# Two-layer hybrid trunk with routed experts, one core: later input turn in the expert loop, logits in one batch, result rows gathered through two buffers

### Which function is being tuned?

```python
x = x + gate1 * jnp.einsum('bsd,de->bse', mix, lw['w_out'])
h2 = (rms_norm(x, lw['norm2']) * (1 + scale2) + shift2).reshape(B * S, D_MODEL)
eid, wt = route(h2, lw['w_router'], lw['b_router'])   # 16 experts: top 1 of 4 groups, top 2 in it
...
def expert_block(args):                                # blocks of 128 tokens
    xi, e = args
    a = jnp.einsum('cd,df->cf', xi, w_gate[e])         # 1024 -> 512
    b = jnp.einsum('cd,df->cf', xi, w_up[e])
    return jnp.einsum('cf,fd->cd', jax.nn.silu(a) * b, w_down[e])
...
x = x + gate2 * y                                      # y: weighted sum of the two experts' rows
```

### Which lines change?

In the expert loop the turn of the next expert's input rows, its cast and its split move from the first half of up to the second; the first two weight splits come before the first x_low. The logits of all tiles are made after the last turn of h2, in bank 0, and the output product uses four banks. The first modulation group of the next layer moves to another area, its bias load waits for the last sum of squares, and ScalarE and VectorE wait for its stores ahead of the expert loop. The gathered rows have two buffers instead of five, so that a gather of tile 2 or later waits until the combine of two tiles before is done; the two gathers of a tile have separate semaphores. The rows of gate2 are loaded after all expert results are stored, ahead of the gathers. Where n_over is zero GpSimd issues two small transfers in place of two semaphore increments.

```diff
@@ -394,7 +394,8 @@
         y_out = [signal(f"y_out{b}", 16 * NB2 // 2, 16) for b in range(2)]
         w0_a = signal("y1_weighted", NT)
         g2_in = signal("gate2_in", 32)
-        yy_in = [signal(f"y_rows{t}_in", 32) for t in range(NT)]
+        y1_in = [signal(f"y1_in{b}", 16 * (3 if b == 0 else 2)) for b in range(2)]
+        y2_in = [signal(f"y2_in{b}", 16 * (3 if b == 0 else 2)) for b in range(2)]
         cb_v = signal("combined", NT)
         fin_out = sem("fin_out")
 
@@ -571,8 +572,8 @@
         def mod_area(l, g):
 
             if g == 0:
-                return ((w_(11264, 512), w_(11776, 512)) if l == 0 else
-                        (branch[:, 6528:7040], branch[:, 7040:7552]))
+                c = 11264 if l == 0 else 13312
+                return w_(c, 512), w_(c + 512, 512)
             c = 8 * T + 512 + 1024 * (g - 1)
             return branch[:, c:c + 512], branch[:, c + 512:c + 1024]
 
@@ -582,9 +583,9 @@
         hd = [w_(13312 + 512 * b, 512) for b in range(2)]
         hdT = [w_(14336 + 512 * b, 512) for b in range(2)]
         yb = [w_(15360 + D * b, D) for b in range(2)]
-        y1 = [w_(5120 + D * t, D) for t in range(NT)]
-        y2 = [w_(12288 + D * t, D) for t in range(NT)]
-        gate2 = w_(10240, 2 * D).rearrange("p (s d) -> p s d", s=2)
+        y1 = [w_(11264 + 2 * D * b, D) for b in range(2)]
+        y2 = [w_(11264 + 2 * D * b + D, D) for b in range(2)]
+        gate2 = w_(15360, 2 * D).rearrange("p (s d) -> p s d", s=2)
         exb = [w_(10240 + D * b, D) for b in range(2)]
         ehd = w_(16384, FF)
         eyb = [branch[:, D * b:D * (b + 1)] for b in range(2)]
@@ -610,7 +611,7 @@
         r_le = take(branch, OVER * NE).rearrange("p (b e) -> p b e", b=OVER)
         r_eo = take(branch, OVER)
         r_mod = [take(branch, NT) for _ in range(2)]
-        assert at[0] <= 6528, at[0]
+        assert at[0] <= 12 * T, at[0]
 
         def flat(a):
             return a.rearrange("p a b -> p (a b)")
@@ -963,32 +964,26 @@
                                          h2[:, tt, k * P:(k + 1) * P], ident)
                     i.then_inc(h2_p.sem, 1)
 
-                def logits(tt):
-                    if tt == 0:
-                        pe.wait_ge(const_in, 32)
-                    w(pe, h2_a, l, tt + 1)
-                    w(pe, h2_q, l, tt + 1)
-                    for k in range(KD):
-                        i = mm(ps[:, 3, tt * NE:(tt + 1) * NE], h2T[:, k, tok(tt)], w_rt[:, k * NE:(k + 1) * NE], k, KD)
-                    if tt == NT - 1:
-                        i.then_inc(lo_p.sem, 1)
-
                 for tt in range(NT):
                     for half in range(2):
                         q = 2 * tt + half
                         wt = loaded(f"out{half}")
-                        if q >= 3:
-                            w(pe, x_v, l, q - 2)
+                        if q >= 4:
+                            w(pe, x_v, l, q - 3)
                         for k in range(KD):
-                            i = mm(bank(q % 3), mixT[:, k, tok(tt)], wt[:, k * 512:(k + 1) * 512], k, KD)
+                            i = mm(bank(q % 4), mixT[:, k, tok(tt)], wt[:, k * 512:(k + 1) * 512], k, KD)
                         i.then_inc(w_p.sem, 1)
                     if tt >= 1:
                         turn_h2(tt - 1)
-                    if tt >= 2:
-                        logits(tt - 2)
-                logits(NT - 2)
                 turn_h2(NT - 1)
-                logits(NT - 1)
+
+                pe.wait_ge(const_in, 32)
+                w(pe, h2_a, l, NT)
+                w(pe, h2_q, l, NT)
+                for tt in range(NT):
+                    for k in range(KD):
+                        i = mm(ps[:, 0, tt * NE:(tt + 1) * NE], h2T[:, k, tok(tt)], w_rt[:, k * NE:(k + 1) * NE], k, KD)
+                i.then_inc(lo_p.sem, 1)
 
                 if l + 1 < LAYERS:
                     mod_group(l + 1, 0, 4)
@@ -1083,7 +1078,7 @@
                 for n, (kind, e, h) in enumerate(turns):
                     if kind == "gate" and h == 1 and e >= 1:
                         turn_hidden(e - 1)
-                    if kind == "up" and h == 0 and e + 1 < NE:
+                    if kind == "up" and h == 1 and e + 1 < NE:
                         turn_rows(e + 1)
                     if kind == "down" and h == 0 and e == NE - 1:
                         turn_hidden(e)
@@ -1326,7 +1321,7 @@
                         take_h2(tt - 1)
                 take_h2(NT - 1)
                 w(act, lo_p, l, 1)
-                A(flat(r_sc), bank(3, NT * NE), ACT.Sigmoid).then_inc(sc_a.sem, 1)
+                A(flat(r_sc), bank(0, NT * NE), ACT.Sigmoid).then_inc(sc_a.sem, 1)
                 if l + 1 < LAYERS:
                     take_mods(l + 1, 0, 4)
                 def pair(j, n0):
@@ -1378,6 +1373,8 @@
                 for n in range(HIGH):
                     cast(n)
                 w(act, tk_v, l, 1)
+                if l + 1 < LAYERS:
+                    act.wait_ge(mod_st, 64 * (NGRP * (l + 1) + 1))
                 rows_high(0)
                 for n, (kind, e, h) in enumerate(turns):
                     if kind == "gate" and h == 1:
@@ -1419,8 +1416,8 @@
                     w(act, y_out[b], l, 16 * NB2 // 2)
 
                 def weigh(tt):
-                    w(act, yy_in[tt], l, 32)
-                    A(y1[tt], y1[tt], ACT.Copy, scale=r_wn[0][:, tt:tt + 1]).then_inc(w0_a.sem, 1)
+                    w(act, y1_in[tt % 2], l, 16 * (tt // 2 + 1))
+                    A(y1[tt % 2], y1[tt % 2], ACT.Copy, scale=r_wn[0][:, tt:tt + 1]).then_inc(w0_a.sem, 1)
 
                 weigh(0)
                 for tt in range(NT):
@@ -1685,7 +1682,7 @@
                         w(V, w_p, l, q + 1)
                         if q >= 1:
                             w(V, x_v, l, q)
-                        step.do(TT(out=out_tmp, in0=bank(q % 3), in1=gate1[:, cond_of(tt), cs], op=ALU.mult))
+                        step.do(TT(out=out_tmp, in0=bank(q % 4), in1=gate1[:, cond_of(tt), cs], op=ALU.mult))
                         TT(out=xh[:, tt, cs], in0=xh[:, tt, cs], in1=out_tmp, op=ALU.add).then_inc(x_v.sem, 1)
 
                 def norm_mid(tt):
@@ -1812,6 +1809,8 @@
                 V.tensor_copy(slots_u[:, 0:NTAB], ps[:, 2, 0:NTAB]).then_inc(tk_v.sem, 1)
                 w(V, de_v, l, 1)
                 w(V, tk_v, l, 1)
+                if l + 1 < LAYERS:
+                    V.wait_ge(mod_st, 64 * (NGRP * (l + 1) + 1))
 
                 def pair(j, n0):
                     for b in range(2):
@@ -1838,15 +1837,17 @@
                     w(V, eq_a, l, e + 1)
                     TT(out=eh_low, in0=bank(4), in1=eh_high.bitcast(F32), op=ALU.subtract).then_inc(eq_v.sem, 1)
 
+                for n in range(2):
+                    low(n)
                 rows_low(0)
-                for n in range(HIGH - 1):
+                for n in range(2, HIGH - 1):
                     low(n)
                 for n, (kind, e, h) in enumerate(turns):
                     if kind == "gate" and h == 1 and e >= 1:
                         hidden_low(e - 1)
-                    if kind == "up" and h == 0 and e + 1 < NE:
-                        rows_low(e + 1)
                     if kind == "up" and h == 1:
+                        if e + 1 < NE:
+                            rows_low(e + 1)
                         w(V, es_a, l, e + 1)
                         w(V, eh_p, l, n + 1)
                         TT(out=ehd, in0=ehd, in1=bank(3), op=ALU.mult).then_inc(ed_v.sem, 1)
@@ -1866,11 +1867,13 @@
                 w(V, g2_in, l, 32)
                 w(V, y_p, l, 2 * NB2)
                 for tt in range(NT):
+                    b = tt % 2
                     w(V, w0_a, l, tt + 1)
-                    step.do(STT(out=y1[tt], in0=y2[tt], scalar=r_wn[1][:, tt:tt + 1], in1=y1[tt], op0=ALU.mult,
+                    w(V, y2_in[b], l, 16 * (tt // 2 + 1))
+                    step.do(STT(out=y1[b], in0=y2[b], scalar=r_wn[1][:, tt:tt + 1], in1=y1[b], op0=ALU.mult,
                                 op1=ALU.add))
-                    step.do(TT(out=y1[tt], in0=y1[tt], in1=gate2[:, cond_of(tt), :], op=ALU.mult))
-                    TT(out=xr[:, tt, :], in0=xh[:, tt, :], in1=y1[tt], op=ALU.add).then_inc(cb_v.sem, 1)
+                    step.do(TT(out=y1[b], in0=y1[b], in1=gate2[:, cond_of(tt), :], op=ALU.mult))
+                    TT(out=xr[:, tt, :], in0=xh[:, tt, :], in1=y1[b], op=ALU.add).then_inc(cb_v.sem, 1)
                     if l + 1 < LAYERS and tt >= 1:
                         norm_in(l + 1, tt - 1)
                 if l + 1 < LAYERS:
@@ -2016,6 +2019,7 @@
                     w(G, h2_v, l, tt + 1)
                     G.dma_start(h2_dram[tok(tt), :], h2[:, tt, :]).then_inc(h2_out.sem, 16)
                 if l + 1 < LAYERS:
+                    w(G, ssq2, l, NT)
                     load_bias(l + 1, 0)
                 w(G, lo_p, l, 1)
                 if l + 1 < LAYERS:
@@ -2057,34 +2061,33 @@
```

(25 more changed lines are left out.)

### What does the profiler show before the change?

The page is one execution under the profiler, slowest core; times in us unless marked ns, Lnnn a source line. Parts: engine busy times, 40 slices in busy tenths (PEclk is TensorE's granted clock), DMA queues, the critical chain, the costliest instruction groups (busy, mean ns, idle before and its releaser), DMA issues.

```text
span 2483.4 us, 25328 instructions
## 1 busy us (share of the span) xinstructions
PE 2189.6 (88%) x10527; PEld 1654.5 (67%) x10527; DVE 1194.3 (48%) x1490; ACT 811.9 (33%) x998; POOL 241.3 (10%) x200
## 2 busy tenths in 40 slices
PE   1999989899999969999759999997999996799992
PEld 0587765388886547777637766645888844677771
DVE  0293234232322468887556622524223235788883
ACT  1123423010000137777432244211000012577771
POOL 2132010100000020000021301002000000100002
PEclk9999989999999969999979998998999996899996
DMA  7225330211124369999641334011021133799983
GB/s 267 88 88 203 136 145 1 102 52 68 35 102 153 110 233 373 381 381 377 244 168 68 131 122 158 9 68 51 35 102 68 54 125 119 277 378 386 381 338 144
DMA packets 113877, 417.13 MB, mean 168 GB/s; under 512 B 7768, under 2 KB 9928, under 8 KB 89056
## 3 DMA queue, kind: packets, MB, share of 16 engines
q1 hardware_dynamic: 89056, 329.27, 35.7%
q0 software_dynamic: 19920, 68.31, 7.4%
q10 hardware_dynamic: 4784, 17.87, 1.8%
HBM read 378.89 MB, written 36.54 MB: 167 GB/s over the span
## 4 chain that ended last, share of the span: by engine, by line
PE 71%; DVE 16%; ACT 6%; issue 3%; DMA 3%; SPq 0%; ACTq 0%; PEldq 0%; POOL 0%; DVEq 0%; POOLq 0%
PE ps L645 60%; DVE expert_low L1827 7%; ACT expert_high L1364 2%; PE ps L760 2%; PE ps L656 2%; PE ps L773 2%; DVE x_low L1833 2%; DMA ring_lo<-in_w_mod_dram 1%; ACT branch L1397 1%; ACT x_high L1369 1%; DVE work L1852 1%; DVE hidden_low L1839 1%; DVE work L1595 1%; PE ps L911 1%; PE ps L761 1%
## 5 line engine op out<-in xcount | busy, mean ns | idle before, releaser
L1827 DVE TENSOR_TENSOR expert_low<-ring_lo,expert_high 128x2048 fp32r<-128x2048 f32 x192 | 432.9, 2285 | 26.9 <-ACT expert_high L1364 26.9
L1364 ACT ACTIVATE expert_high<-ring_lo 128x2048 fp32r<-128x2048 f32 x192 | 367.3, 1915 | 158.7 <-PE ps L645 133.1
L645 PE MATMUL ps<-ring_lo,hT 128*128 128x512 f32 (+1 forms) x800 | 314.5, 552 | 12.5 <-ACT hT L1198 12.3
L645 PEld LDWEIGHTS ps<-ring_lo,hT 128*128 128x128 f32 x800 | 150.9, 191 | 164.1 <-issue 160.4
L645 PE MATMUL ps<-expert_high,x_high 128*128 128x512 f32 x512 | 207.5, 405 | 9.6 <-DVE expert_low L1827 9.6
L645 PE MATMUL ps<-branch,ring_lo 128*128 128x320 f32 x768 | 214.4, 432 | 0.0
L645 PE MATMUL ps<-expert_high,x_low 128*128 128x512 f32 x512 | 201.9, 394 | 0.0
L645 PE MATMUL ps<-expert_low,x_high 128*128 128x512 f32 x512 | 200.9, 392 | 0.0
L1313 ACT ACTIVATE work<-ps 128x640 f32<-128x640 f32 x48 | 33.7, 703 | 501.7 <-PE ps L645 501.7
L645 PE MATMUL ps<-h_hi,w_hi 128*128 128x320 f32 x768 | 186.2, 324 | 1.7 <-issue 1.7
L645 PEld LDWEIGHTS ps<-branch,ring_lo 128*128 128x128 f32 x768 | 143.6, 190 | 53.3
(11 more groups left out here) (272 smaller groups left out, 3195.6 us busy)
## 6 DMA issues: line engine op xcount, KB each, us to landing
ring_lo<-in_w_gate_dram SPq DMA_DIRECT2D x64, 1024.0 KB, 8.4
ring_lo<-in_w_up_dram SPq DMA_DIRECT2D x64, 1024.0 KB, 7.1
ring_lo<-in_w_down_dram SPq DMA_DIRECT2D x64, 1024.0 KB, 7.5
ring_lo<-in_w_in_dram SPq DMA_DIRECT2D x26, 2048.0 KB, 7.9
ring_lo<-in_w_mod_dram SPq DMA_DIRECT2D x24, 2048.0 KB, 13.0
y_dram<-branch ACTq DMA_DIRECT2D x32, 512.0 KB, 8.9
ring_lo<-in_w_out_dram SPq DMA_DIRECT2D x4, 2048.0 KB, 8.9
work<-mod_dram POOLq DMA_DIRECT2D x12, 512.0 KB, 9.0
```

Of the source, the lines that this page charges most:

```text
L645: return pe.matmul(out, lhsT, rhs, start=(k == 0), stop=(k == n - 1))
L1364: A(e_high[n % HIGH], e_raw[n % RAW], ACT.Copy).then_inc(ec_a.sem, 1)
L1827: TT(out=e_low[n % RAW], in0=e_raw[n % RAW], in1=e_high[n % HIGH].bitcast(F32), op=ALU.subtract).then_inc(el_v.sem, 1)
```

### What were the times without the change?

| | |
|---|---|
| time, median of 3 runs | 2485.23 us (2482.18 to 2489.31) |
| the profiled execution | 2485.23 us, span 2483.4 us |
| mean granted TensorE clock | 0.944 of full speed |
| busy | PE 2189.6 us (88%), PEld 67%, DVE 1194.3 (48%), ACT 811.9 (33%), POOL 10% |
| chain that ended last | PE 71%, DVE 16%, ACT 6%, issue 3%, DMA 3% |
| one expert in the loop (starts of the same cast, 2268.05 and 2287.46) | 19.41 us |
| expert loops | about 930 to 1225 us and 2144 to 2438 us |
| granted clock in the first loop (930 to 1210 us), DMA share | 1.00, 0.99 (376 GB/s) |
| combines | 1246 to 1272 us and 2453 to 2472 us |

### What was expected?

It took the expert loop (19.40 us an expert), the router's logits and each layer's combine to set the end; +10, +5 and +17, less about 2 at the second layer's start, gave +30: 2514 us, range 2497 to 2530.

### What happened to the run time?

The kernel now needs 1.7% more time.

The changed kernel takes 2527.49 us (median of 4 runs, 2525.85 to 2529.52), the kernel before beside it 2487.09 us. The ratio is 1.0166, with a 95% interval of 1.0147 to 1.0184: slower by 40 us. The profiled execution has a span of 2523.8 us; the same operations run, and the chain that ended last has moved from VectorE (16% before, 7% now) to TensorE (77%).

What follows compares the result with a forecast made beforehand.

Steps and rivals of the forecast that it cites:

- Expert loop: In the experts' steps, one more expert_high cast ahead of x_high delays the down product: +0.35 us an expert, +10 over 30.
- Logits: In the router, two or three batches move behind an idle gap with a lower clock: about +2.3 us a layer, +5.
- Combine: At each layer's end, gathers of tiles 2 to 4 wait (about 6 and 5 us), gate2 loads come first: +17 together.
- The gate rows ahead of the gathers: At each layer's end, 1 MB of gate2 rows loads before the gathers: +2 to +3 us each.
- Start of the loops: At the second layer's start of the experts, two splits ahead of the x_low gain about 2 us.
- The way to the other side: In the experts' steps, VectorE's order holds back hidden_low; later turn removes the 1.5 us wait: 2460 us; faster 0.07.

### Why was the prediction right, and which term of it was mis-sized?

The forecast was 2514 us, slower by 30; the kernel took 2527.5, slower by 40. (30 us on the 2485.2 known then give 2515, not 2514.) The loss has no single cause. Three parts of the change cost about the same in the traces: the later turn of the input rows in the expert loop 14.0 us, the router's logits in one batch 12.0 us, and the two buffers and late gate rows of the combine 14.6 us. Each was told apart by putting that part back alone: the ratio to the kernel before falls from 1.0166 to 1.0126, 1.0135 and 1.0094. These falls make up 14.3 of the 16.6 thousandths, each uncertain by about 2.5, so the sizes below are those of the traces. Moving the next layer's first modulation group, whose waits stand ahead of the first layer's expert loop, had no run of its own, so a cost of an us or two there is not excluded.

**Expert loop: forecast +10 us, measured +14.0.** The forecast said that a further weight cast ahead of the input rows' high part on ScalarE (x_high) delays their low part on VectorE (x_low), and by that the next gate product, and that the slack behind it would not take it all up. That is what the trace shows: TensorE waits 1.23 us for x_low, and one expert takes 19.86 us instead of 19.41. With the turn, cast and split put back, it takes 19.41 again. The forecast had 0.35 us an expert instead of 0.45: it put 6.35 us from the gate product's start to that of the down product, and the trace has 6.50 (2282.29 to 2288.79), of which 3.11 pass before the cast that waits for the gate product can start, where the forecast had 2.85 and a hand-over. Thirty times 0.45 make 13.5; the rest is a balance, as the first two steps of each loop lose 0.8 to 1.3 us and the last expert takes 1.05 us less. The forecast put it all down to ScalarE's order. That is too narrow: with the old order on ScalarE and VectorE and only TensorE's turn left late, an expert takes 19.77 us, because x_high then waits for the turn and VectorE works without a gap from x_low to hidden_low, the low part of the hidden tile that the down product needs. Either order loses; only the early turn with the early split does not.

The Trainium skill ("TensorE: Matmul & The Clock Gate", Architectural detail: the array is 16× 32×32, not 1× 128×128) states that ScalarE and VectorE are strictly first in, first out. The traces agree: x_high, whose input was turned by about 2298.2 us, starts at 2299.67, when the two casts ahead of it have ended.

**Logits: forecast +5 us, measured +12.0. This is the term that was mis-sized.** The forecast had the right mechanism: batches moved from behind a running product, where 16 matmuls took 1.86 us, to behind an idle gap in which the granted clock falls to 0.50. But it put this at 2.3 us a layer, for "two or three" batches at up to 3.57 us each. It is three, and its own figures for three give 5.1 us; it gives no reason for less than half of that. In the kernel before, the three batches between output products took 1.86 us each and the two behind the gap 3.57 and 3.56, and the clock rose only with the 512-column products behind them. Now all five stand behind the gap, and all run at 0.50: 17.22 us instead of 12.7. The gap itself is 5.09 us where it was 4.09. Together that is 5.5 of the 6.0 us a layer; the rest was not followed up. With the logits back between the output products, the stretch from the mixers' first gated product to the scores is 6.0 us shorter in each layer, 365.9 instead of 371.85 us. That the clock makes most of the loss is shown by the kernel with six extra 512-column products in the gap: the batch falls to 13.0 us and 5.1 and 4.8 us come back in the two layers, with more work on TensorE. The profiled execution has another 1.5 us in the first layer's stretch, from a fall of the clock to 0.50 at the mixers' first products; no other trace repeats it.

The Trainium skill ("TensorE: Matmul & The Clock Gate", Part 1) states that a busy TensorE is let up to 2.4 GHz and that idleness throttles it. The fall in the 5.09 us gap agrees. The batch doesn't: TensorE is busy for 4.00 of 4.00 us in window after window of it, at 0.50, and in the kernel with extra products the clock fell from 1.00 to 0.50 with no gap. Here the measurement decides.

**Combine: forecast +17 us, measured +14.6.** With two pairs of buffers, the gathers of the third, fourth and fifth tile wait for an earlier tile's combine. That part was put at 11 us and cost 12.4. In the last layer VectorE waits 4.18 us for the third tile's rows and 4.61 for the fifth's. The path of such a wait is longer than the forecast had it: from the end of the first tile's combine (2488.13) it takes 2.3 us until the second of the two gathers begins to be issued and 5.5 us more until its rows have landed, 7.9 us in all to the third tile's start, against the 3.7 us of the tile in between. The forecast had 5.3 for one gather and 1.15 for the weighing. The gate rows ahead of the gathers were put at 4 to 6 us and cost 2.2: loaded early, with two pairs of buffers kept, they let the first tile start sooner, but the third and the fifth tile wait as before. With the whole combine put back, 14.4 us return. The size is that of one execution: in the four other traces that keep the changed combine it costs 15.2 to 21.8 us, so 17 is no worse an answer than 14.6.

The Trainium skill ("DMA: Bandwidth & Descriptors", Anatomy of one DMA) gives about 2.0 us plus the bytes over 436 GB/s for a transfer issued by GpSimd. By that, 512 KB would take 3.2 us, as an estimate; the trace has 5.49, 5.92 and 6.45 us for the three gathers on the chain that ended last. By the page's figure the third tile would, as an estimate, have waited about 1.9 us instead of 4.18. Here too the measurement decides.

**Start of the loops: forecast -2 us in the second layer, measured -1.1 there and -0.5 in the first.** In the second layer all seven kernels with the two splits ahead of x_low take 42.8 to 43.0 us from the scores to the first gate product, against 43.94 before. In the first layer, which also has the waits for the moved modulation group, they take 41.4 to 44.5 against 41.9, so the -0.5 says nothing. No run puts the two splits back alone, so that they make the gain is not shown.

**The way to the other side** was that VectorE's order holds back hidden_low and that a later x_low would free it, with 2460 us. The first half was right: before, VectorE went without a gap from split to hidden_low, and now hidden_low waits 0.84 us for hidden_high instead. But hidden_high stands on ScalarE behind the cast that waits for the gate product, and the gate product starts later. So the wait only moves: 1.23 us ahead of the gate product and 0.25 ahead of the down product, where there was one of 1.26 (the forecast's 1.5 was too high for the idle time that the trace shows; counted from start to start of the products it is 1.42).

### What carries over to other kernels?

In a loop whose engines work in fixed order, a move of one operation by one place is priced by following both chains that leave it until they meet again, here the one through the gate product and the one through VectorE's unbroken row. Here small-column matmuls were cheap behind wide ones: between output products the router's logits cost 1.86 us a tile, and gathered in a batch behind an idle gap 3.44 us. A double buffer for gathered rows pays only if the issue of the gathers and their landing fit within one tile's work; here 7.9 us against 3.7 us made two waits of 4.2 and 4.6 us in the five tiles of the last layer.

### What had not been expected of the hardware

A back-to-back row of 80 matmuls with 16 columns ran for 17.22 us at a granted clock of 0.50 with TensorE busy all the time, and with wide products ahead of it, it began at 1.00 and fell to 0.50 on its way (0.64 in the second window of 4 us), without a gap. Six products of no use, 5.5 us of TensorE's time a layer, made the kernel about 0.3% faster (ratio 1.0137 against 1.0166).
